# Three waits of VectorE on GpSimd's weight splits in each channel tile of a depthwise convolution

### Which function is being tuned?

```python
a = a_in[..., :D_CONV] * jax.nn.sigmoid(a_in[..., D_CONV:])
apad = jnp.concatenate([hist, a], axis=1)
a = causal_dwconv(apad, W['w_dw'], W['b_dw'])      # 31 taps, 1024 channels
y_a = jax.nn.silu(layer_norm(a, ...)) @ W['w_pa']
...
gates = jax.nn.sigmoid(gl)                         # 3 * 1024 columns of h @ w_in
u = jax.nn.gelu(b_in)[..., :D_GMLP]                # 1024 columns more
```

### What does the change do?

In front of the taps with m = 7, 17 and 27 of each channel tile i, VectorE waits until `w_split` has come to 3i + 40, 3i + 41 and 3i + 42, that is until the tiles up to 3i + 39, 3i + 40 and 3i + 41 are split.

```diff
+            YIELD = (7, 17, 27)
             with dve.Fori(0, KT) as i:
...
                 for m, w in enumerate(list(range(2, CONV_W)) + [0]):
+                    if m in YIELD:
+                        dve.wait_ge(w_split, 3 * i + (N_GATE + 7 + YIELD.index(m)))
                     for c, (a, b) in enumerate(halves):
                         dve.wait_ge(conv_ch, 2 * CONV_W * i + (2 * m + c + 1))
                         nc.vector.scalar_tensor_tensor(conv[:, a:b], row[:, w + a:w + b], tap[:, w:w + 1], conv[:, a:b],
```

### Where does the old version spend its time?

How to read it: one execution, slowest core, us unless ns; L and a number is a source line. 1 busy time by engine, 2 the same in 40 slices (tenths; PEclk the granted TensorE clock), 3 DMA queues, 4 the chain that set the end, 5 groups by cost and what they waited for, 6 DMA issues and landing times.

```text
span 2964.3 us, 37748 instructions
## 1 busy us (share of the span) xinstructions
PE 2556.6 (86%) x14370; PEld 2403.5 (81%) x14370; DVE 1416.6 (48%) x2149; ACT 536.7 (18%) x680; POOL 1438.2 (49%) x593
## 2 busy tenths in 40 slices
PE   7799799996646469987677999999779999999998
PEld 7689769996646469976544579999779999999997
DVE  1521289999999970089656721221262221221212
ACT  2223551110000001241134520000120011001101
POOL 3432204446887874658012335655564455444542
PEclk6899899997868779989569999999989999999999
DMA  6122201132212124321220025653101111111112
GB/s 250 39 55 67 82 3 48 43 94 72 73 51 64 58 69 119 101 93 43 78 75 22 11 82 188 225 161 133 42 15 50 43 35 46 50 46 35 42 46 79
DMA packets 258050, 217.08 MB, mean 73 GB/s; under 512 B 10529, under 2 KB 236931, under 8 KB 257725
## 3 DMA queue, kind: packets, MB, share of 16 engines
q1 hardware_dynamic: 222164, 127.29, 14.8%
q10 hardware_dynamic: 35817, 88.84, 9.1%
HBM read 163.90 MB, written 52.20 MB: 73 GB/s over the span
## 4 chain that ended last, share of the span: by engine, by line
PE 67%; DVE 12%; POOL 11%; issue 5%; DMA 2%; ACT 2%; SPq 0%; DVEq 0%; ACTq 0%; POOLq 0%
PE acc L1566 57%; POOL whi L519 10%; PE acc L1841 2%; DVE mx L1428 1%; PE acc L1534 1%; DVE score L1200 1%; DVE st L1109 1%; DMA raw<-in_w_in_dram 1%; PE acc L1792 1%; PE acc L1578 1%; PE aux L1587 1%; PE acc L1816 1%; POOL wlo L522 1%; PE acc L1787 1%; DVE probs L1424 1%
## 5 line engine op out<-in xcount | busy, mean ns | idle before, releaser
L1566 PE MATMUL acc<-xa,whi 128*128 128x364 f32 x4176 | 1054.9, 334 | 196.9 <-POOL wlo L522 185.6
L519 POOL TENSOR_TENSOR whi<-raw,one 128x1024 fp32r<-128x1024 f32 (+2 forms) x201 | 604.3, 3006 | 806.7 <-PE acc L1566 801.9
L1566 PEld LDWEIGHTS acc<-xa,whi 128*128 128x128 f32 x4176 | 754.2, 192 | 199.9 <-POOL wlo L522 186.3
L1566 PE MATMUL acc<-xa,wlo 128*128 128x364 f32 x2088 | 694.5, 333 | 0.0
L1566 PE MATMUL acc<-xb,whi 128*128 128x364 f32 x2160 | 535.9, 329 | 3.4 <-POOL wlo L522 3.4
L522 POOL TENSOR_TENSOR wlo<-raw,whi 128x1024 fp32r<-128x1024 f32 (+2 forms) x201 | 435.0, 2164 | 15.7
L1566 PEld LDWEIGHTS acc<-xa,wlo 128*128 128x128 f32 x2088 | 400.1, 192 | 0.0
L1566 PE MATMUL acc<-xf,whi 128*128 128x364 f32 x1536 | 382.1, 330 | 6.3 <-issue 6.3
L1566 PEld LDWEIGHTS acc<-xb,whi 128*128 128x128 f32 x2160 | 384.0, 189 | 3.8 <-POOL wlo L522 3.8
L1566 PE MATMUL acc<-xb,wlo 128*128 128x364 f32 x1080 | 355.3, 329 | 0.0
L1274 DVE SCALAR_TENSOR_TENSOR st<-apad,wdwT,st 128x559 f32<-128x559 f32 x480 | 342.3, 789 | 0.0
(11 more groups left out here) (251 smaller groups left out, 2618.5 us busy)
## 6 DMA issues: line engine op xcount, KB each, us to landing
raw<-in_w_in_dram SPq DMA_DIRECT2D x72, 512.0 KB, 3.8
wmod<-in_w_ada_dram SPq DMA_DIRECT2D x32, 512.0 KB, 4.7
raw<-in_w_dram SPq DMA_DIRECT2D x32, 512.0 KB, 4.1
raw<-in_w_dram SPq DMA_DIRECT2D x64, 256.0 KB, 2.8
gate_d<-st ACTq DMA_DIRECT2D x24, 546.0 KB, 3.6
st<-gate_d ACTq DMA_DIRECT2D x24, 546.0 KB, 4.9
m_d<-st ACTq DMA_DIRECT2D x16, 546.0 KB, 3.6
st<-m_d ACTq DMA_DIRECT2D x16, 546.0 KB, 5.6
```

The source lines that it names most:

```text
L519: nc.gpsimd.tensor_tensor(whi[:, s, 0:k, 0:m], part, one[:, 0:1].unsqueeze(2).broadcast_to([P, k, m]), ALU.mult).then_inc(w_hi, 1)
L1566: last = nc.tensor.matmul(acc[0:m, s, c, 0:CW], w[:, s, k, 0:m], x[:, half, k, CW * c:CW * (c + 1)], start=(k == 0 and p == 0), stop=(k == ...
```

### How fast was the old version?

| | us |
|---|---|
| median of 3 runs | 2963.36 (2963.22 to 2965.72) |
| span of the profiled execution | 2964.3 |
| PE busy | 2556.6 (86%) |
| DVE busy | 1416.6 (48%) |
| POOL busy | 1438.2 (49%) |
| ACT busy | 536.7 (18%) |

### Faster or slower?

The kernel now needs 2.7% less time.

| | before | after |
|---|---|---|
| median of 4 runs on one chip, us | 2964.54 (2963.22 to 2966.08) | 2887.94 (2883.87 to 2894.73) |
| span of the profiled execution | 2964.3 | 2893.0 |
| convolution, first tails to last copy | 677.6 to 1092.5 | 675.9 to 1189.0 |
| product of tile 64 ends (its modulation starts) | 1257.8 | 1164.3 |
| means of the layer norm start | 1267.3 | 1195.7 |

The ratio is 0.973, with a 95% interval of 0.971 to 0.975. The profiled execution of after lies 5.1 us above the median of its runs. Behind the layer norm's means both traces take the same time, so the whole difference lies ahead of them.

The account below looks back on a forecast made before the run. VectorE's gapless convolution taps hold GpSimd's splits, so TensorE waits; product 64 releases the layer norm. VectorE's taps, splits, sums and hand-backs less overlap, then three products, end it 63.3 us earlier: 2963.4 - 63.3 gives 2900 us, range 2886 to 2925.

Parts of the forecast that it names:

- GpSimd gets in at met waits too: Rival: in the convolution a small gap in VectorE's stream lets GpSimd in; 2888 us from the bounds, no chance of its own.
- it is the whole gapless stream that holds it: Convolution: a GpSimd instruction that becomes ready within VectorE's tap stream is held until VectorE stops; one `whi` took 38.78 us.
- so it is three tiles for each channel tile: Convolution: GpSimd splits three tiles per channel tile, at m = 17, m = 27 and the end, where it did two.
- product 64: TensorE's product of tile 64, forecast to release the layer norm, ending at 1194.6 instead of 1257.95, 63.3 us earlier.
- 17 were forecast: VectorE's stops in the convolution: at m = 17 and m = 27, and at m = 7 only in the first channel tile.
- Only a part of the 185.6 us: TensorE's eight waits for `wlo` in the convolution total 185.6 us; only a third comes back, as splits cost VectorE time.
- The exclusion as a sum: Convolution: VectorE's stream and GpSimd's instructions exclude each other, so the stage's time is the sum of both.
- The terms 45.9, 4.36 and 2.55: Convolution, us each: VectorE's part of a channel tile 45.9, a GpSimd split of one tile 4.36, a GpSimd sum 2.55.
- The overlap: GpSimd work hidden in VectorE's pauses at channel tile boundaries: 1.15 us each taken (bounds 0 and 2.3), 8.1 us off.
- 4.36 + 0.1: Each VectorE stop in the convolution: a split of 4.36 us plus a hand-back of 0.1 us (bounds 0 and 0.88).
- The rival of 3026: Rival: pauses in short turn keep TensorE's clock at the lower level for whole products; 3026 us, chance 0.03.
- The `whi` is not long by itself: Against the rival that VectorE doesn't hold the long `whi`, so each stop lasts 33 us more: 3690 us, chance 0.02.

Follow-up runs that it names:

- e5: Kernel after, but VectorE pauses for its own last half tap instead of waiting for `w_split`, and ScalarE writes `whi` of tiles 35 to 66: 2842.1 us.
- e1: Kernel after, but at m = 7, 17 and 27 VectorE waits for its own last half tap instead of `w_split`: 2890.2 us.
- e6: Kernel after, but GpSimd writes each gate's `wlo` twice with a wait between, 24 more instructions: 2938.8 us.
- e7: As e1, but with a pause ahead of every second tap, 14 in each channel tile in place of 3: 2926.3 us.
- e8: Kernel after, but with only one of the three waits, at m = 17: 2885.0 us.

### Why was the prediction right in its direction and wrong in its size?

2900 was forecast with a range of 2886 to 2925. Measured are 2887.9; against the 2963.36 of the forecast's base the ratio 0.9734 gives 2884.5 (2878.9 to 2890.2 by its interval), just below the range, in the place of the rival "GpSimd gets in at met waits too", whose price was 2888.

**The step that failed** is the reading that "it is the whole gapless stream that holds it", and what was built on it, "so it is three tiles for each channel tile". It is true of 77 of the 78 requests that come 4.6 us or more into a run of taps, and of every one in the trace of before. It isn't true of an early one. And early requests are just what the stops make: when GpSimd is behind, TensorE has almost done the tile before, so the next buffer comes free soon after the split. The idle time before the `whi` in after is 3.45 and 3.73 us in such places, where it is 7.4 to 10.5 at most others within the taps. From this four things follow:

- *Pace.* Tile 62 was forecast to be split at 1153.0; in after it is split at 1114.5, and product 64 ends at 1164.3, not 1194.6. The stretch holds 29 splits, of the tiles 38 to 66 (38 tiles are split when it begins, one fewer than in before).
- *Stops.* With GpSimd ahead, 16 of the 24 waits are met. VectorE really stops 8 times, 17 were forecast.
- *More work of GpSimd falls into the convolution.* The forecast had VectorE's taps pay for the splits up to tile 62 and six sums; they paid for 29 splits and 14 sums. So the convolution ended at 1189.0, not at about 1165.
- *What releases the layer norm.* The forecast said product 64, and named anything else as what would make it wrong. It is the convolution's end: TensorE waits 23.7 us for it and for the modulation 0.5 us behind it.

The means start at 1195.7, where the forecast's own steps give 1194.6 + 9.5 = 1204.1 (9.5 lies between the two in before). That is 8 us of the 12 by which 2900 lies above 2887.9. The other 4 are the run: the profiled execution lies 5.1 us above its median, and the forecast had allowed 0.9. So 2900 came near by two errors that partly cancelled: product 64 is 93.5 us earlier than before in place of 63.3, which alone would have given 2964.3 - 93.5 = 2870.8 for the span, and 22.2 of it is given back at the convolution's end (2893.0).

The rival that came closest named the right event (GpSimd gets in elsewhere), but for the wrong reason. A met wait doesn't let it in (758.94 above). And it had the price from the bounds of the same sum, with TensorE at the end; the end is VectorE's.

**What held.**
- *Only a part of the 185.6 us.* A third was forecast; the gain was 77 us, two fifths, since every split costs VectorE its time. The runs bear out this exchange: taking 1.91 us from each split gave 48 us (e5 against e1), adding 2.4 to each gate's cost 51 (e6 against after).
- *The exclusion as a sum.* The terms 45.9, 4.36 and 2.55 give 528 where 513 was measured. The overlap is 15.3 us over eight channel tiles, 1.9 for each: within the bounds of 0 and 2.3, with 1.15 taken. In e1, e7 and e8 it is 2.8 to 3.1, above them, so the upper bound was too low. (A channel tile of before, 679.00 to 731.33, is 52.33 us and not the 52.31 of the forecast, which moves nothing.)
- *A stop of VectorE.* 35.6 us in 8 stops is 4.45, against 4.36 + 0.1.
- *TensorE's clock.* The rival of 3026 needed products that stay at the lower level. The granted clock is 0.88 over the stretch where it was 0.76, and product 64 is done 93.5 us earlier; there is no sign of products that stay slow.
- *The `whi` is not long by itself.* Of 29 in after, the median is 2.3 us, and with a pause at every second tap the longest is 2.53. The Trainium skill ("Perfetto Trace Analysis", GPSIMD Engine Instruction) distrusts reported lengths; here they agreed with the spacing of starts and with what waited for them in every trace.
- *Which rule of the port is nearer.* The Trainium skill ("SBUF — State Buffer", Who interferes with whom) has the first issuer keep the shared port pair for its own instruction alone. I set it aside for the 38.78 us of one row. For requests within 2.75 us of a first tap, a pause or a GpSimd instruction it is what the traces show, 65 times in 65; for those of 4.6 us and later it isn't, 77 times in 78.

**What stays open.** Why the window closes, why it closes at about 2.8 us after a first tap but between 4.2 and 4.7 us after a pause or a GpSimd instruction, and why one request got in at 6.2 us. No run changed the length or the kind of the taps. And the start of the convolution differs by 8 us between traces (669.4 to 677.6, in before, after, e1, e7 and e8) of kernels that are the same up to there. Since the convolution now sets the end, that should go straight into the time, where before it was covered; the wider spread of after's runs (10.9 us against 2.9) fits this, but no run tests it.

### What carries over to other kernels?

A gapless stream of short two-input VectorE instructions can starve GpSimd for its whole length. A pause in the stream (0.35 us) ends that; it needn't wait for anybody. Once GpSimd gets in, count VectorE's and GpSimd's instructions on SBUF as one queue: the stage lasts about as long as both together (1 to 5% less here), so the next gain comes from taking work off either of them (a copy to ScalarE was worth 48 us), and not from feeding TensorE better. Before a rule is built on the rows of one trace, ask which cases these rows can't contain: here every request came late in the stream, and the change made early ones.

### What did the runs show of the hardware?

- A waiting two-input GpSimd instruction got in between two VectorE instructions when it came within 2.7 us of a first tap, or 4.2 us of a pause or a GpSimd instruction; of 78 that came 4.6 us or more into the stream, 77 were held until VectorE paused, for up to 38.8 us.
- A GpSimd memset of 128x1 isn't held in the same place (0.10 us within the stream).
- When GpSimd is in, VectorE's next tap takes its time on top (half taps of 2.44 us beside a `whi` and 2.94 beside a `wlo`, where most take 0.79), and one half tap goes between `whi` and `wlo`.
- A pause, that is a wait for one's own last instruction, costs VectorE 0.35 us.
- ScalarE makes the same copy of 128x1024 in 1.06 us, and isn't held by VectorE's stream (e5: 1.04 to 1.06 us over 32 copies).
